# The conformer branch's layer norm by a 1/512 tile and a ScalarE root, with the convolution moved behind the u projection

## Chip, cores and metric

The program runs on all 8 cores of one Trainium2 chip. Each core works on one of the eight prompts and on 16 of the 128 sample sequences; there is no traffic between cores. The metric is the device time in microseconds of the slowest core.

## What is computed

A decoder trunk of four layers. Each layer computes x + rmsnorm(mixer(rmsnorm(x))). The layers with even index use a short gated convolution and a pooling mixer, those with odd index a chunked spatial gate (C) and a conformer convolution (D). The change touches D alone, cut here from the reference:

```python
def layer_norm(x, g, b):
    xf = x.astype(jnp.float32)
    mu = jnp.mean(xf, axis=-1, keepdims=True)
    xc = xf - mu
    y = xc * lax.rsqrt(jnp.mean(xc * xc, axis=-1, keepdims=True) + EPS)
    return (y * g.astype(jnp.float32) + b.astype(jnp.float32)).astype(x.dtype)

def conformer_conv_mixer(za, zb, zg, hist, dw_w, dw_b, ln_g, ln_b):
    glu = za * jax.nn.sigmoid(zb)
    y, new_hist = causal_depthwise_conv(glu, hist, dw_w)
    y = layer_norm(y + dw_b.astype(y.dtype), ln_g, ln_b)
    return jax.nn.silu(y) * jax.nn.silu(zg), new_hist
```

D_MODEL is 1024, a branch has 512 features, the prompt 2048 rows and a core's samples 16 x 8 = 128 rows.

## The kernel before

The work is 36 steps: 4 layers of 9 blocks. Blocks 0 to 3 and 5 to 8 hold 256 prompt rows each, block 4 the 128 sample rows. All five engines run a program written out by hand, in order; semaphores tie them together (`wait_ge` ahead of an instruction, `then_inc` behind it). No scheduler moves anything.

Activations stand with features on the partitions: a projected part is a PSUM unit of 128 x 1024 (4 groups of 128 features, each with 256 rows). Three such units rotate (`unit_table`, from the order in `PESEQ`): a part may be written once the part three places ahead in that order has been read.

TensorE in an odd prompt step (`odd` in `pe_program`): projections za and zb (`inproj`, 32 matmuls each, L309), the broadcast of the previous step's layer norm (`ln_bcast`, L362), gc, v (`v_rows`, L319), the two out projections of the previous step (`outproj`, L339), the depthwise convolution (`conv`, L404, 128 small matmuls), the first transpose of the next step's input (`h_turn`, L353), u, the column sums for the layer norm (`stats`, L416), the second transpose, gd, and the spatial mix (L450). A sample step has u and gd ahead of the convolution.

D's chain. ScalarE makes tanh(zb/2) (L588) and VectorE the gated product XE (L833). SyncE then issues 16 transfers (L1116) that lay XE out for the convolution. ScalarE adds the bias (L625, tile YN in BIG), VectorE casts it (L863, YBF) and ScalarE squares it (L629, YSQ). `stats` sums both over the features with a column of ones, 16 matmuls of one column. ScalarE scales the sums (L635), GpSimd works out 1/sd and mean/sd in five small instructions (`ln_scale`, L991 to L1001), VectorE puts both on diagonals (L870), and in the next step `ln_bcast` spreads them over the partitions, in float32. There VectorE, behind XE, multiplies and subtracts (`ln_rows`, L685 and L687), ScalarE applies gain, bias and silu (`ln_silu`, L521, four instructions) and VectorE multiplies by silu(gd) (`y_d`, L695). That product is what `outproj` waits for. Then follow, in the order of the engines, the batch statistics of v (L850), the next step's input norm, and for each out tile a square sum (L503), two GpSimd instructions and the row update (`post_rows`, L672 and L675).

The input projection of a step waits for both transposed tiles of its input, copied from PSUM by ScalarE (`h_evac`, L474).

## Time and profile before

| | us |
|---|---|
| median of 3 runs | 1251.95 (1248.86 to 1403.32) |
| the profiled execution, own time | 1253.79 |
| its span, slowest core (core 6) | 1252.7 |
| TensorE busy in it | 1116.1 (89%) |
| VectorE, ScalarE, GpSimd busy | 719.4, 478.0, 185.9 |
| mean granted TensorE clock, core 6 | 0.969 |

Busy time is the sum of the recorded instructions. An idle time is shown in brackets behind the instruction that came after it, with what released that instruction; "L339 <- DVE YB L695" reads: the out projection started when VectorE's `y_d` was done. TensorE's instructions overlap a little, so the length of a stretch of it is best read from one start to the next. Per engine, only what the longest chain runs through costs time.

### The profile page before, as it was taken

What the parts mean: (1) busy time and instruction counts of PE and PEld (TensorE: products, weight loads), DVE (VectorE), ACT (ScalarE), POOL (GpSimd) and SP (SyncE); (2) the same over time, 40 slices, a digit from 0 to 9 for tenths busy, and PEclk for the clock granted to TensorE, in tenths of its full rate; (3) what the DMA queues carried; (4) which work ended last, traced back from release to release, by engine and by line L of the source; (5) the groups of instructions that cost most, each with busy time, mean ns of one, the idle gap of its engine ahead of it and who ended that gap; (6) DMA issues with size and microseconds to landing.
All of it is one profiled execution on the core that took longest, in us unless ns stands there. A gap on an engine that the chain in (4) does not pass through costs nothing.

```text
span 1252.7 us, 28607 instructions; the slowest of 8 cores (1245.0 to 1252.7 us)
## 1 busy us (share of the span) xinstructions
PE 1116.1 (89%) x11128; PEld 860.3 (69%) x11164; DVE 719.4 (57%) x1059; ACT 478.0 (38%) x761; POOL 185.9 (15%) x388
## 2 busy tenths in 40 slices
PE   3599989999889978899889998999989997889994
PEld 2487777777767756777567787888767775677762
DVE  3367876774455543456466777677545554446554
ACT  2234334442344433344433443343334434244431
POOL 2022110112111011011211212011111110011100
PEclk9799999999999989999999999999989997999998
DMA  9967731239984355234699134122783244623221
GB/s 163 176 142 135 192 120 35 69 87 187 192 185 115 92 133 140 59 97 123 104 186 173 68 103 141 64 68 87 130 196 91 81 103 128 159 67 106 73 67 41
DMA packets 74757, 146.46 MB, mean 117 GB/s; under 512 B 10720, under 2 KB 44384, under 8 KB 74592
## 3 DMA queue, kind: packets, MB, share of 16 engines
q1 hardware_dynamic: 41056, 110.81, 29.6%
q0 software_dynamic: 33568, 33.82, 20.3%
q8 instruction: 90, 1.47, 0.5%
q14 instruction: 43, 0.35, 0.1%
HBM read 115.57 MB, written 40.50 MB: 125 GB/s over the span
## 4 chain that ended last, share of the span: by engine, by line
PE 63%; DVE 10%; DMA 9%; ACT 6%; issue 5%; SPq 5%; POOL 1%; DVEq 0%; ACTq 0%; POOLq 0%
PE U L309 40%; PE U L339 14%; PE U L404 5%; SPq L1116 4%; DMA RING<-w_in 3%; PE HT L353 2%; DMA BIG<-XEB 2%; ACT BIG L521 2%; DVE XEB L833 1%; ACT T L588 1%; DVE YB L695 1%; DMA BIG<-st_d 1%; DMA y_p<-XT 1%; DVE BIG L687 1%; DVE BIG L685 1%
## 5 line engine op out<-in xcount | busy, mean ns | idle before, releaser
L309 PE MATMUL U<-H,RING 128*128 128x256 bf16 (+1 forms) x6336 | 684.5, 269 | 11.6 <-DMA RING<-w_in 4.7
L309 PEld LDWEIGHTS U<-H,RING 128*128 128x128 bf16 x6336 | 592.3, 99 | 81.6 <-issue 14.1
L339 PE MATMUL U<-RING,YB 128*128 128x512 bf16 x1070 | 245.2, 388 | 40.4 <-DVE YB L695 39.5
L339 PEld LDWEIGHTS U<-RING,YB 128*128 128x128 bf16 x1088 | 107.3, 100 | 174.7 <-issue 59.2
L672 DVE SCALAR_TENSOR_TENSOR U<-U,SM,GPOST 128x1024 f32<-128x1024 f32 x68 | 87.8, 1291 | 62.7 <-POOL SM L973 62.0
L959 POOL TENSOR_SCALAR SM<-SM 128x2 f32<-128x2 f32 (+1 forms) x36 | 8.7, 243 | 727.4 <-ACT HB L486 727.4
L662 DVE SCALAR_TENSOR_TENSOR HB<-XT,SM,GPRE 128x1024 bf16<-128x1024 f32 x68 | 84.5, 1281 | 27.2 <-POOL SM L962 20.7
L503 ACT ACTIVATE T<-U 128x1024 bf16<-128x1024 f32 x68 | 69.5, 1022 | 70.1 <-PE U L339 69.7
L404 PE MATMUL U<-BIG,WP 128*32 128x256 bf16 (+1 forms) x2304 | 72.0, 288 | 26.0 <-DMA BIG<-XEB 22.2
L474 ACT ACTIVATE H<-HT 128x1024 bf16<-128x1024 bf16 x68 | 69.3, 1019 | 54.5 <-PE HT L353 54.5
L404 PEld LDWEIGHTS U<-BIG,WP 128*32 128x32 bf16 x2304 | 63.8, 103 | 36.9 <-issue 33.6
L675 DVE TENSOR_TENSOR XT<-XT,U 128x1024 f32<-128x1024 f32 x68 | 83.1, 1221 | 7.1
L486 ACT ACTIVATE HB<-XT 128x1024 bf16<-128x1024 f32 x68 | 70.9, 1044 | 24.3 <-DMA XT<-y_p 13.0
L353 PE MATMUL HT<-IDB,HB 128*128 128x128 bf16 x544 | 42.9, 223 | 37.3 <-DVE HB L662 32.8
L789 DVE SCALAR_TENSOR_TENSOR T<-BIG,PAR,T 128x256 f32<-128x256 f32 (+1 forms) x144 | 56.6, 465 | 28.6 <-ACT T L551 28.6
L833 DVE SCALAR_TENSOR_TENSOR XEB<-T,U 128x1024 bf16<-128x1024 f32 (+1 forms) x18 | 21.0, 1164 | 89.3 <-ACT T L588 89.3
L521 ACT ACTIVATE BIG<-BIG,PAR 128x256 f32<-128x256 f32 (+1 forms) x72 | 36.5, 577 | 80.0 <-DVE BIG L687 80.0
L319 PE MATMUL U<-RING,H 128*128 128x512 bf16 x254 | 59.3, 386 | 8.1 <-DVE T L839 7.3
L353 PEld LDWEIGHTS HT<-IDB,HB 128*128 128x128 bf16 x544 | 33.9, 99 | 47.1 <-issue 44.0
L551 ACT ACTIVATE T<-BIG,PAR 128x256 f32<-128x256 f32 (+1 forms) x72 | 29.8, 485 | 77.8 <-DVE BIG L775 77.8
L588 ACT ACTIVATE T<-U 128x1024 f32<-128x1024 f32 (+1 forms) x18 | 17.5, 974 | 108.3 <-PE U L309 108.3
L625 ACT ACTIVATE BIG<-U,PAR 128x256 f32<-128x256 f32 (+1 forms) x72 | 27.4, 463 | 63.9 <-PE U L404 63.9
(90 smaller groups left out, 883.2 us busy)
## 6 DMA issues: line engine op xcount, KB each, us to landing
y_p<-XT SPq DMA_DIRECT2D x64, 512.0 KB, 3.5
RING<-w_in POOLq DMA_DIRECT2D x24, 1024.0 KB, 26.3
XT<-y_p SPq DMA_DIRECT2D x48, 512.0 KB, 5.0
BIG<-XEB SPq DMA_DIRECT2D x256, 71.8 KB, 2.1
XT<-xp SPq DMA_DIRECT2D x16, 512.0 KB, 5.9
RING<-w_out POOLq DMA_DIRECT2D x8, 1024.0 KB, 39.2
BIG<-XEB SPq DMA_DIRECT2D x32, 152.0 KB, 3.5
GPRE<-norm_pre SPq DMA_DIRECT2D x4, 512.0 KB, 7.1
```

Source lines behind the costliest of these rows:

```text
L309: ins = pe.matmul(u4(st, name)[:, g, :], lhsT=RING[:, slot(st, c), k, g * 128:(g + 1) * 128], rhs=H[:, st.si % 2, k, 0:st.n], start=(k == ...
L319: ins = pe.matmul(un(st, "v")[:, ti * 512:(ti + 1) * 512], lhsT=H[:, st.si % 2, k, ti * 128:(ti + 1) * 128], rhs=RING[:, slot(st, 3), k, : ...
L339: ins = pe.matmul(un(st, name)[:, hf * 512:(hf + 1) * 512], lhsT=YB[:, k, ti * 128:(ti + 1) * 128], rhs=RING[:, slot(st, 6 + hf), k, :], s ...
L353: ins = pe.transpose(out=HT[:, k, :], in_=HB[:, ti, k * 128:(k + 1) * 128], identity=IDB[:, :])
L404: ins = pe.matmul(u4(st, "conv")[32 * j:32 * j + 32, J, :], lhsT=WP4[:, m_, q, :], rhs=rhs, start=(m_ == 0), stop=(m_ == 7), tile_position ...
L474: return a.activation(out=out, in_=in_, func=AF.Copy)
L486: a.activation(out=HB[:, ti, :], in_=XT[:, q % NX, :], func=AF.Square, scale=1.0 / 32.0, accum_out=MSP[:, ti:ti + 1]).then_inc(*S.msp.up(( ...
L503: a.activation(out=YSQ[:, :], in_=un(st, "out%d" % ti), func=AF.Square, scale=1.0 / 32.0, accum_out=MSO[:, ti:ti + 1]).then_inc(*S.mso.up( ...
L521: ins = a.activation(out=YN[:, g, :], in_=YN[:, g, :], func=AF.Silu, scale=CLG[:, st.i, g:g + 1], bias=CLB[:, st.i, g:g + 1])
L662: v.scalar_tensor_tensor(out=HB[:, ti, :], in0=XT[:, q % NX, :], scalar=RSP[:, ti:ti + 1], in1=GPRE[:, :], op0=ALU.mult, op1=ALU.mult).the ...
L672: v.scalar_tensor_tensor(out=o, in0=o, scalar=RSO[:, ti:ti + 1], in1=GPOST[:, :], op0=ALU.mult, op1=ALU.mult).then_inc(*S.og.up((st.si, ti)))
L675: v.tensor_tensor(out=x, in0=x, in1=o, op=ALU.add).then_inc(*S.xn.up((st.si, ti)))
```

## The change

The layer norm's sums become matmuls with a 128 x 128 bf16 tile of 1/512 (MEANB), whose result stands on all partitions at once: `ln_mean` gives the mean, VectorE subtracts it (`ln_center`), ScalarE squares the centred value (`ln_square`), `ln_var` gives the variance, ScalarE takes its root (`ln_dev`, Sqrt into the new tile RST), VectorE takes the reciprocal of it and multiplies (`ln_scale`). GpSimd's five instructions, the diagonals, the float32 broadcast and ScalarE's scaling go. In a prompt step the convolution stands behind u, `ln_mean` and the second transpose behind gd. The variance stands in the next step behind its first projection. Of a sample step both sums stand in the next step, behind the first and the second projection. The signals and small tiles follow; nothing else changes. The core of the diff:

```diff
-         "odd": ("za", "zb", "gc", "v", "O0", "O1", "conv", "u", "gd", "mix"),
+         "odd": ("za", "zb", "gc", "v", "O0", "O1", "u", "conv", "gd", "mix"),
          "odd samples": ("za", "zb", "gc", "v", "O0", "O1", "u", "gd", "conv", "mix")}
...
-    ONESB = sb("ONESB", [128, 1], BF16)
+    MEANB = sb("MEANB", [128, 128], BF16)
     PAR = sb("PAR", [128, 88])
-    DG = sb("DG", [128, 4, 128])
+    RST = sb("RST", [128, 256])
...
+    EPSC = SM[:, 18:19]
...
-        def ln_bcast(st):
-            if st is None or st.par == 0:
-                return
-            pe.wait_ge(*S.ldg.at(st.si))
-            for j in range(2):
-                for ti in range(st.nt):
-                    ins = pe.matmul(ML[:, j * 256 + ti * 128:j * 256 + (ti + 1) * 128], lhsT=ONESF[:, :],
-                                    rhs=DG[:, 2 * j + ti, :], start=True, stop=True)
-            ins.then_inc(*S.lnb.up(st.si))
-
         def even(st):
             inproj(st, 0)
+            if st.prev is not None and st.prev.par == 1:
+                ln_var(st.prev)
             inproj(st, 1)
-            ln_bcast(st.prev)
...
-        def stats(st):
+        def ln_mean(st):
+
             pe.wait_ge(*S.ybf.at(st.si))
+            if st.prev.par == 1:
+                pe.wait_ge(*S.yc.at(st.prev.si))
+            for g in range(4):
+                ins = pe.matmul(ML[:, 0:st.n], lhsT=MEANB[:, :], rhs=g4(st, YBF)[:, g, :], start=(g == 0), stop=(g == 3))
+            ins.then_inc(*S.lnm.up(st.si))
+
+        def ln_var(st):
+
             pe.wait_ge(*S.ysq.at(st.si))
             if st.prev.par == 1:
-                pe.wait_ge(*S.yn.at((st.prev.si, 1)))
-            for ti in range(st.nt):
-                for j, src in enumerate((YBF, YSQ)):
-                    for g in range(4):
-                        ins = pe.matmul(ML[:, 2 * j + ti:2 * j + ti + 1], lhsT=g4(st, src)[:, g, ti * 128:(ti + 1) * 128],
-                                        rhs=ONESB[:, :], start=(g == 0), stop=(g == 3))
-            ins.then_inc(*S.lns.up(st.si))
+                pe.wait_ge(*S.rst.at(st.prev.si))
+            for g in range(4):
+                ins = pe.matmul(ML[:, 256:256 + st.n], lhsT=MEANB[:, :], rhs=g4(st, YSQ)[:, g, :], start=(g == 0), stop=(g == 3))
+            ins.then_inc(*S.lnv.up(st.si))
 
         def odd(st):
             inproj(st, 0)
+            if st.prev.kind == "s":
+                ln_mean(st.prev)
+            elif st.prev.par == 1:
+                ln_var(st.prev)
             inproj(st, 1)
-            ln_bcast(st.prev)
+            if st.prev.kind == "s":
+                ln_var(st.prev)
             inproj(st, 2)
             v_rows(st)
             outproj(st.prev, 0)
             outproj(st.prev, 1)
             if st.kind == "p":
+                inproj(st, 4)
                 conv(st)
                 h_turn(st.nx, 0)
-                inproj(st, 4)
-                stats(st)
+                inproj(st, 5)
+                ln_mean(st)
                 h_turn(st.nx, 1)
-                inproj(st, 5)
             else:
                 inproj(st, 4)
                 inproj(st, 5)
                 conv(st)
                 h_turn(st.nx, 0)
-                stats(st)
                 h_turn(st.nx, 1)
...
-        ln_bcast(steps[-1])
+        ln_var(steps[-1])
...
+        def ln_square(st):
+            a.wait_ge(*S.yc.at(st.si))
+            a.wait_ge(*S.mso.at((st.prev.si, st.prev.nt - 1)))
+            a.activation(out=g4(st, YSQ), in_=yn4(st), func=AF.Square).then_inc(*S.ysq.up(st.si))
+
+        def ln_dev(st):
+
+            a.wait_ge(*S.lnv.at(st.si))
+            if st.prev.par == 1:
+                a.wait_ge(*S.yn.at(st.prev.si))
+            a.activation(out=RST[:, 0:st.n], in_=ML[:, 256:256 + st.n], func=AF.Sqrt, bias=EPSC[:, :]).then_inc(*S.dev.up(st.si))
+
         def ln_silu(st):
-            if st is None or st.par == 0:
-                return
             YN = yn4(st)
-            a.wait_ge(*S.yn.at((st.si, 1)))
+            a.wait_ge(*S.yn.at(st.si))
             for g in range(4):
                 ins = a.activation(out=YN[:, g, :], in_=YN[:, g, :], func=AF.Silu, scale=CLG[:, st.i, g:g + 1],
...
             copy(PX[:, :, :, 15:E], v4(st, u4(st, "p"))).then_inc(*S.px.up(st.si))
+            if st.prev is not None and st.prev.par == 1:
+                ln_dev(st.prev)
...
             copy(g4(st, T0), u4(st, "c")).then_inc(*S.zc.up(st.si))
-            ln_silu(st.prev)
+            if st.prev is not None and st.prev.par == 1:
+                ln_silu(st.prev)
...
+            if st.prev.kind == "s":
+                ln_square(st.prev)
+            elif st.prev.par == 1:
+                ln_dev(st.prev)
             a.wait_ge(*S.pp.at((st.si, "zb")))
+            if st.prev.par == 1:
+                a.wait_ge(*S.lnv.at(st.prev.si))
             a.wait_ge(*(S.xe if st.prev.par == 1 else S.yb).at(st.prev.si))
             if st.prev.par == 1 and st.prev.kind == "s":
                 a.wait_ge(*S.cdf.at(st.prev.si))
             a.activation(out=g4(st, T6), in_=u4(st, "zb"), func=AF.Tanh, scale=0.5).then_inc(*S.th.up(st.si))
-            ln_silu(st.prev)
+            if st.prev.kind == "s":
+                ln_dev(st.prev)
+            if st.prev.par == 1:
+                ln_silu(st.prev)
...
             ins.then_inc(*S.yn0.up(st.si))
-            a.wait_ge(*S.yn0.at(st.si))
-            a.wait_ge(*S.mso.at((st.prev.si, st.prev.nt - 1)))
-            a.activation(out=g4(st, YSQ), in_=YN, func=AF.Square).then_inc(*S.ysq.up(st.si))
             h_evac(st.nx, 0)
-            a.wait_ge(*S.lns.at(st.si))
-            if st.prev.par == 1:
-                a.wait_ge(*S.lrs.at(st.prev.si))
-            k = 3 - st.nt
-            a.activation(out=LST[:, 0:4:k], in_=ML[:, 0:4:k], func=AF.Identity, scale=1.0 / 512).then_inc(*S.lst.up(st.si))
             h_evac(st.nx, 1)
             if st.kind == "p":
                 gd_silu(st)
+                ln_square(st)
...
+        ln_dev(steps[-1])
         ln_silu(steps[-1])
...
-        def ln_rows(st):
-            if st is None or st.par == 0:
-                return
+        def ln_center(st):
             YN = yn4(st)
-            rb = ML[:, 0:st.n].unsqueeze(1).broadcast_to([128, 4, st.n])
-            mb = ML[:, 256:256 + st.n].unsqueeze(1).broadcast_to([128, 4, st.n])
-            v.wait_ge(*S.lnb.at(st.si))
+            v.wait_ge(*S.lnm.at(st.si))
+            v.wait_ge(*S.yn0.at(st.si))
+            v.wait_ge(*S.ybf.at(st.si))
+            v.tensor_tensor(out=YN, in0=YN, in1=ML[:, 0:st.n].unsqueeze(1).broadcast_to([128, 4, st.n]),
+                            op=ALU.subtract).then_inc(*S.yc.up(st.si))
+
+        def ln_scale(st):
+            YN = yn4(st)
+            v.wait_ge(*S.dev.at(st.si))
+            v.reciprocal(out=RST[:, 0:st.n], in_=RST[:, 0:st.n]).then_inc(*S.rst.up(st.si))
+            v.wait_ge(*S.rst.at(st.si))
             v.wait_ge(*S.ysq.at(st.si))
-            v.tensor_tensor(out=YN, in0=YN, in1=rb, op=ALU.mult).then_inc(*S.yn.up((st.si, 0)))
-            v.wait_ge(*S.yn.at((st.si, 0)))
-            v.tensor_tensor(out=YN, in0=YN, in1=mb, op=ALU.subtract).then_inc(*S.yn.up((st.si, 1)))
+            v.tensor_tensor(out=YN, in0=YN, in1=RST[:, 0:st.n].unsqueeze(1).broadcast_to([128, 4, st.n]),
+                            op=ALU.mult).then_inc(*S.yn.up(st.si))
 
         def y_d(st):
-            if st is None or st.par == 0:
-                return
             v.wait_ge(*S.yn1.at(st.si))
             v.wait_ge(*S.sgd.at(st.si))
             y_free(st)
...
             v.tensor_tensor(out=A2[:, 1:4, :, 3:E], in0=A1[:, 1:4, :, 3:E], in1=A1[:, 1:4, :, 1:E - 2], op=ALU.add).then_inc(
                 *S.a2.up((st.si, 0)))
+            if st.prev is not None and st.prev.par == 1:
+                ln_scale(st.prev)
...
-            ln_rows(st.prev)
-            y_d(st.prev)
+            if st.prev is not None and st.prev.par == 1:
+                y_d(st.prev)
...
+            if st.prev.kind == "s":
+                ln_center(st.prev)
+            elif st.prev.par == 1:
+                ln_scale(st.prev)
...
             v.wait_ge(*S.xe.at(st.si))
             if st.kind == "p":
                 v.tensor_copy(out=GH[:, :, :], in_=XE[:, :, 0, T:T + 30]).then_inc(*S.gh.up(st.si))
-            ln_rows(st.prev)
-            y_d(st.prev)
+            if st.prev.kind == "s":
+                ln_scale(st.prev)
+            if st.prev.par == 1:
+                y_d(st.prev)
...
             if st.kind == "s":
                 gate(st)
-            v.wait_ge(*S.yn0.at(st.si))
-            v.tensor_copy(out=g4(st, YBF), in_=yn4(st)).then_inc(*S.ybf.up(st.si))
-            if st.kind == "p":
+                v.wait_ge(*S.yn0.at(st.si))
+                v.tensor_copy(out=g4(st, YBF), in_=yn4(st)).then_inc(*S.ybf.up(st.si))
+            else:
                 gate(st)
-            v.wait_ge(*S.lrs.at(st.si))
-            if st.prev.par == 1:
-                v.wait_ge(*S.lnb.at(st.prev.si))
-            k = 3 - st.nt
-            v.tensor_tensor(out=DG[:, 0:4:k, :], in0=IDENT[:, :].unsqueeze(1).broadcast_to([128, 2 * st.nt, 128]),
-                            in1=LRS[:, 0:4:k].unsqueeze(2).broadcast_to([128, 2 * st.nt, 128]), op=ALU.mult).then_inc(
-                *S.ldg.up(st.si))
+                v.wait_ge(*S.yn0.at(st.si))
+                v.tensor_copy(out=g4(st, YBF), in_=yn4(st)).then_inc(*S.ybf.up(st.si))
+                ln_center(st)
             v.wait_ge(*S.pp.at((st.si, "mix")))
...
+        v.memset(EPSC[:, :], EPS)
+        v.memset(MEANB[:, :], 1.0 / 512)
...
-        ln_rows(steps[-1])
+        ln_scale(steps[-1])
...
             p.tensor_tensor(out=RS[:, 0:nt], in0=VE[:, 0:nt], in1=MHALF[:, 0:nt], op=ALU.pow).then_inc(*S.rs.up(st.si))
-
-        def ln_scale(st):
...
-            p.wait_ge(*S.lt.at((st.si, 2)))
-            p.tensor_tensor(out=LRS[:, 0:nt], in0=LW[:, 0:nt], in1=MHALF[:, 0:nt], op=ALU.pow).then_inc(*S.lt.up((st.si, 3)))
-            p.wait_ge(*S.lt.at((st.si, 3)))
-            p.tensor_tensor(out=LRS[:, 2:2 + nt], in0=LST[:, 0:nt], in1=LRS[:, 0:nt], op=ALU.mult).then_inc(*S.lrs.up(st.si))
 
...
             if st.ends:
                 load_chunk(n0 + 4)
-            if st.par == 1:
-                ln_scale(st)
             if st.ends:
                 load_chunk(n0 + 5)
```

The places that it moves, for one odd prompt step behind another. First TensorE before, behind the out projections. L404 is the convolution, L353 the transposes, L309 an input projection (here u), L416 the sums (`stats`):

```order
L404 MATMUL U<-BIG,WP 32x256 [waits s_nt,s_rv]
L404 MATMUL U<-BIG,WP 32x256 x127
L353 MATMUL HT<-IDB,HB 128x128 [waits s_h,s_hev]
L353 MATMUL HT<-IDB,HB 128x128 x7
L309 MATMUL U<-H,RING 128x256 [waits s_xn]
L309 MATMUL U<-H,RING 128x256 x31
L416 MATMUL ML<-ONESB,T 128x1 [waits s_ybf,s_ysq,s_yn]
L416 MATMUL ML<-ONESB,T 128x1 x15
L353 MATMUL HT<-IDB,HB 128x128 [waits s_h,s_hev]
L353 MATMUL HT<-IDB,HB 128x128 x7
```

And after, from the same place (L305 is now an input projection, L391 the convolution, L349 the transposes, L401 `ln_mean`):

```order
L305 MATMUL U<-H,RING 128x256 [waits s_nt]
L305 MATMUL U<-H,RING 128x256 x31
L391 MATMUL U<-BIG,WP 32x256 [waits s_xn,s_rv]
L391 MATMUL U<-BIG,WP 32x256 x127
L349 MATMUL HT<-IDB,HB 128x128 [waits s_h,s_hev]
L349 MATMUL HT<-IDB,HB 128x128 x7
L305 MATMUL U<-H,RING 128x256 [waits s_xn]
L305 MATMUL U<-H,RING 128x256 x31
L401 MATMUL ML<-T,MEANB 128x256 [waits s_ybf,s_yc]
L401 MATMUL ML<-T,MEANB 128x256 x3
L349 MATMUL HT<-IDB,HB 128x128 [waits s_h,s_hev]
```

The first projection behind the out projections is u, which waits for v to be read (s_nt); the convolution now waits for the first out tile's row update (s_xn). One projection, gd, lies ahead of `ln_mean` and the second transpose.

ScalarE at the start of an odd step before (L573 silu of gd, L588 tanh, L521 the silu of the layer norm, L594 silu of gc):

```order
L474 ACTIVATE H<-HT 128x8x128 [waits s_ht]
L573 ACTIVATE BIG<-U 128x1024 [waits s_pp,s_yd]
L588 ACTIVATE T<-U 128x1024 [waits s_pp,s_xe]
L521 ACTIVATE BIG<-BIG,PAR 128x256 [waits s_yn]
L521 ACTIVATE BIG<-BIG,PAR 128x256 x3
L594 ACTIVATE T<-U 128x1024 [waits s_pp,s_ym]
```

And after (L515 `ln_square`, L522 `ln_dev`, L604 tanh, L528 silu):

```order
L471 ACTIVATE H<-HT 128x8x128 [waits s_ht]
L583 ACTIVATE BIG<-U 128x1024 [waits s_pp,s_yd]
L515 ACTIVATE T<-BIG 128x1024 [waits s_yc,s_mso]
L522 ACTIVATE RST<-ML,SM 128x256 [waits s_lnv,s_yn]
L604 ACTIVATE T<-U 128x1024 [waits s_pp,s_lnv,s_xe]
L528 ACTIVATE BIG<-BIG,PAR 128x256 [waits s_yn]
L528 ACTIVATE BIG<-BIG,PAR 128x256 x3
L613 ACTIVATE T<-U 128x1024 [waits s_pp,s_ym]
```

Square and root stand between silu of gd and tanh, and the square that stood ahead of the first copy of the transposed input is gone from there.

VectorE before, from the gate (L813) through the mix (L881, L889), XE (L833), the two layer norm passes and `y_d` (L695):

```order
L813 TENSOR_TENSOR T<-U,T 128x1024 [waits s_pp,s_sgc]
L870 TENSOR_TENSOR DG<-IDENT,SM 128x512 [waits s_lrs,s_lnb]
L881 SCALAR_TENSOR_TENSOR T<-U,PAR,BIAS 128x256 [waits s_pp]
L881 SCALAR_TENSOR_TENSOR T<-U,PAR,BIAS 128x256 x3
L889 TENSOR_TENSOR YB<-T 128x1024 [waits s_mt,s_gm,s_pp]
L827 COPY XEB<-PH 128x4x30 [waits s_rv,s_gh]
L833 SCALAR_TENSOR_TENSOR XEB<-T,U 128x4x256 [waits s_th,s_pp]
L845 COPY PH<-XEB 128x120 [waits s_xe]
L685 TENSOR_TENSOR BIG<-BIG,ML 128x1024 [waits s_lnb,s_ysq]
L687 TENSOR_TENSOR BIG<-BIG,ML 128x1024 [waits s_yn]
L695 TENSOR_TENSOR YB<-BIG 128x1024 [waits s_yn1,s_sgd,s_pp]
```

And after (L695 is now `ln_center`, L701 and L704 `ln_scale`, L855 XE, L711 `y_d`):

```order
L831 TENSOR_TENSOR T<-U,T 128x1024 [waits s_pp,s_sgc]
L891 CAST T<-BIG 128x1024 [waits s_yn0]
L695 TENSOR_TENSOR BIG<-BIG,ML 128x1024 [waits s_lnm,s_yn0,s_ybf]
L901 SCALAR_TENSOR_TENSOR T<-U,PAR,BIAS 128x256 [waits s_pp]
L901 SCALAR_TENSOR_TENSOR T<-U,PAR,BIAS 128x256 x3
L909 TENSOR_TENSOR YB<-T 128x1024 [waits s_mt,s_gm,s_pp]
L701 RECIPROCAL RST<-RST 128x256 [waits s_dev]
L704 TENSOR_TENSOR BIG<-BIG,RST 128x1024 [waits s_rst,s_ysq]
L849 COPY XEB<-PH 128x4x30 [waits s_rv,s_gh]
L855 SCALAR_TENSOR_TENSOR XEB<-T,U 128x4x256 [waits s_th,s_pp]
L867 COPY PH<-XEB 128x120 [waits s_xe]
L711 TENSOR_TENSOR YB<-BIG 128x1024 [waits s_yn1,s_sgd,s_pp]
```

One pass over the data moved ahead of the mix, the other one, with the reciprocal, ahead of XE.

## Rows read from the trace of the kernel before

**Rows 1.** Waits of TensorE over the span: total us, times, longest us.
```profile
PE U L339 <- DVE YB L695: 39.5, 16, 9.1
...
PE U L404 <- DMA BIG<-XEB: 22.2, 6, 5.3
```

**Rows 2.** Timeline of TensorE, one odd prompt step: start us, us taken, engine, line, work.
```profile
371.18 7.15 PE L309 MATMUL U<-H,RING 128*128 128x256 bf16 x64
378.16 1.06 PE L362 MATMUL ML<-DG,ONESF 128*128 128x128 f32 x8
379.06 3.66 PE L309 MATMUL U<-H,RING 128*128 128x256 bf16 x32
...
387.61 7.07 PE L339 MATMUL U<-RING,YB 128*128 128x512 bf16 x32 [1.45 <-DVE YB L695]
394.61 3.71 PE L404 MATMUL U<-BIG,WP 128*32 128x256 bf16 x128
...
402.20 0.54 PE L416 MATMUL ML<-ONESB,T 128*128 128x1 bf16 x16
402.60 0.61 PE L353 MATMUL HT<-IDB,HB 128*128 128x128 bf16 x8
...
406.54 0.61 PE L450 MATMUL U<-WMT,DVN 128*128 128x128 bf16 x8
406.98 1.26 PE L309 MATMUL U<-H,RING 128*128 128x256 bf16 x10
```

**Rows 3.** Timeline of ScalarE and VectorE, the same step.
```profile
378.48 1.02 ACT L588 ACTIVATE T<-U 128x1024 f32<-128x1024 f32 x1 [6.41 <-PE U L309]
...
379.68 1.22 DVE L833 SCALAR_TENSOR_TENSOR XEB<-T,U 128x1024 bf16<-128x1024 f32 x1 [4.99 <-ACT T L588]
...
383.82 2.07 ACT L521 ACTIVATE BIG<-BIG,PAR 128x256 f32<-128x256 f32 x4 [4.32 <-DVE BIG L687]
...
386.13 1.23 DVE L695 TENSOR_TENSOR YB<-BIG 128x1024 bf16<-128x1024 f32 x1 [2.41 <-ACT BIG L521]
...
396.80 1.22 DVE L675 TENSOR_TENSOR XT<-XT,U 128x1024 f32<-128x1024 f32 x1
```

**Rows 4.** Timeline of ScalarE at the program's start.
```profile
6.75 1.28 ACT L486 ACT_TABLE_LOAD   x1 [6.75 <-DMA XT<-xp]
8.05 1.06 ACT L486 ACTIVATE HB<-XT 128x1024 bf16<-128x1024 f32 x1
```

**Rows 5.** Timeline of TensorE, three convolutions that wait for their transfer.
```profile
316.90 5.35 PE L404 MATMUL U<-BIG,WP 128*32 128x256 bf16 x128 [4.54 <-DMA BIG<-XEB]
...
505.06 5.32 PE L404 MATMUL U<-BIG,WP 128*32 128x256 bf16 x128 [4.27 <-DMA BIG<-XEB]
...
618.02 5.16 PE L404 MATMUL U<-BIG,WP 128*32 128x256 bf16 x128 [3.60 <-DMA BIG<-XEB]
```

**Rows 6.** Stretch of the second: us; PE, PEld, DVE, ACT, POOL busy; PEclk; DMA share; GB/s.
```profile
505.00:510.00 5.00, 4.94 (x124) 4.42 (x128) 2.51 (x2) 0.00 (x0) 0.40 (x1) 0.66 0.19 79
```

**Rows 7.** Timeline of TensorE, sample step and the next one's start.
```profile
458.35 9.87 PE L339 MATMUL U<-RING,YB 128*128 128x512 bf16 x32 [5.11 <-DVE YB L695]
...
479.06 0.61 PE L353 MATMUL HT<-IDB,HB 128*128 128x128 bf16 x8 [0.47 <-ACT H L474]
...
481.04 1.18 PE L309 MATMUL U<-H,RING 128*128 128x256 bf16 x5 [1.15 <-ACT H L474]
```

**Rows 8.** Timeline of TensorE, first even step behind an odd one.
```profile
651.11 8.54 PE L339 MATMUL U<-RING,YB 128*128 128x512 bf16 x31 [4.23 <-DVE YB L695]
```

**Rows 9.** Timeline of TensorE, the program's last out projections.
```profile
1236.14 8.22 PE L339 MATMUL U<-RING,YB 128*128 128x512 bf16 x31 [9.08 <-DVE YB L695]
```

**Rows 10.** Groups of instructions by form: busy us, mean ns, idle before.
```profile
L999 POOL TENSOR_TENSOR SM<-SM 128x2 f32<-128x2 f32 x16 | 11.2, 700 | 2.4
...
L736 DVE TENSOR_TENSOR BIG<-BIG 128x256 f32<-128x256 f32 x16 | 6.8, 425 | 1.7
...
L991 POOL TENSOR_TENSOR SM<-SM 128x2 f32<-128x2 f32 x16 | 3.1, 194 | 107.6 <-ACT SM L635 107.5
```

27 lines of the change are left out of this document (5 added, 22 removed).

## The prediction

> **What bounds the kernel now.** I read the page's busy shares first: TensorE has instructions in flight for 89% of the span, so time goes where TensorE is busy or waits. Second its waits [rows 1]: 39.5 us for `y_d`, the last link of the layer norm (16 times, once 9.1), and 22.2 us for the transfer in front of the convolution (6 times, longest 5.3). Third the timeline of one odd prompt step [rows 2]. Its period, za to za, is 406.98 - 371.18 = 35.80 us; inside it are the float32 broadcast (378.16 to 379.06, 0.90), the sums (402.20 to 402.60, 0.40) and one wait for `y_d` of 1.45. All else is projections, convolution and transposes, and the change leaves their number alone. A matmul of 256 columns costs 6.98 / 64 = 0.109 us there. Fourth, the other engines in that step [rows 3]: what decides is not how long they are busy but when tanh, XE and `y_d` are ready.
>
> **The ordinary step** (an odd prompt step behind an odd prompt step: blocks 1, 2, 3, 6, 7, 8 of two layers, 12 in all).
> - Removed: 0.90 + 0.40 + the 1.45 of `y_d` = 2.75 us. GpSimd's five instructions and the diagonals lay beside TensorE's work and save nothing by themselves.
> - Added on TensorE: two sums of 4 matmuls of 256 columns, 4 x 0.109 = 0.44 each, 0.88.
> - Added at the step's end: the second transpose now has only the mix behind it, and the next za waits for ScalarE's copy of it. The sample step has this order today and shows that wait [rows 7]: transposes at 479.06, next za at 481.04, 1.98 us. Transposes and mix fill 0.44 each of it (406.98 - 406.54 for the mix, and the same again for the transposes), leaving 1.10.
> - Added at tanh. Nothing in the trace shows how ScalarE changes its table. It loads one once, at its first instruction [rows 4]: 1.28 us, begun only when the awaited tile had landed, and the activation starts 0.02 later. None follows, so Square, Copy, Silu and Tanh share a table; whether Sqrt does is not shown. Ends: no load, or one ahead of Sqrt and one back, 1.28 each, both behind the waits of their instruction. I take two, as a root is of another kind than the rest. The first lies beside zb: variance at 3.49 + 0.44 = 3.9 us after za's start, load to 5.5, root (a quarter of L521's 2.07 [rows 3]) to 6.1. The second stands between "zb is done" and tanh. Today tanh begins 378.48 - 378.16 = 0.32 after zb; so zb ends at 7.42, load 7.74 to 9.02, tanh to 10.06, XE (1.22, handover 0.18) to 11.46, and v, which takes za's unit and therefore waits for XE, starts at 11.7 (handover 0.25: 386.13 + 1.23 to 387.61) and not at 7.42 + 3.49 = 10.91. That is 0.80 of waiting.
> - `y_d` is early: root 6.1, reciprocal 1.5 (below) to 7.8, product to 9.1, silu behind tanh 10.1 to 12.2, `y_d` by 13.5. The out projection can start at 11.7 + 3.5 = 15.2. The wait is gone.
> - Added 0.88 + 1.10 + 0.80 = 2.78 against 2.75: zero. In these steps the change trades one gap for two. Block 3, in either layer, has a sample step behind it with one input tile, whose only transpose comes early: the 1.10 falls away, -2.2 us in all.
>
> The Trainium skill (ScalarE: Activation LUTs, What ACT_TABLE_LOAD costs) puts a drain of about 1.38 us beside a load of 1.28, 2.66 for a switch; our trace agrees with the load and shows 0.02 between it and its activation, though behind an idle engine [rows 4]. By that rule each tanh is 1.38 later, which is rival 2.
>
> **The reciprocal** (128 x 256) has no counterpart on VectorE. Low end 0.42, what an addition of that form takes; high end from GpSimd, where a power takes 700 ns and a product of the same two columns 194: 3.6 times, so 1.5 us [rows 10]. A division is nearer to the power; I take 1.5. An ordinary step does not notice, since VectorE is free until tanh is done.
>
> The same skill (VectorE: DVE Perf Modes, First, the fixed hardware budget) says that Reciprocal divides iteratively with a repeat count of 8; as an estimate from that, eight times an element's time would be about 2.1 us, and the sum would rise by some 3 us to 1234.
>
> **The convolution behind u.** Six convolutions wait for their transfer [rows 5]; three shown, 12.4 us, the other three 9.8, of which the longest is 5.3 [rows 1], so about 3.4 and 1.1 remain. After such a wait the convolution itself takes 5.3 us and not 3.7, as the granted clock is 0.66 in that stretch, so partly at the lower of the two levels, 1.2 GHz [rows 6], right behind the idle time. u is 3.5 us of work that needs no transfer. Wait, convolution and u together:
> - Block 0 of layer 1: 4.54 + 5.35 + 3.5 = 13.4; after, 4.54 (u inside it) + 3.7 = 8.2. Less the 1.10 of the step's end (no layer norm comes before it): -4.1. Layer 3, with 5.3: -4.1.
> - Block 5: 4.27 + 5.32 + 3.5 = 13.1; after, a new wait of 1.7, 3.5 and 3.7 = 8.9; less 1.1: -3.1. Layer 3, with 3.4: -2.2. The new wait: the sample's norm is worked off wholly in this step, and ScalarE's two loads now lie in a row with it: variance at about 9.2 after za (its first projections run at the lower clock), tanh, load, root 12.2, reciprocal half as long 13.1, product 13.9, load, silu 16.8, `y_d` 17.6, where v ends at 16.1.
> - Block 8 of layer 1: the transfer lands 0.6 later, as XE does, and what is won before it is lost in waiting; from there 5.16 + 3.5 = 8.7 becomes 0.6 + 3.7 = 4.3; less 1.1: -3.3.
> - The short one: -1.1.
> Sum -17.9. What the reordering can spoil: the convolution takes the unit of the first out tile and waits for its row update. Today that ends at 398.02 [rows 3], 10.4 us after the out projection's start; the convolution's turn is at 7.0 + 3.5 = 10.5. The batch statistics of v start later against that start (no `y_d` ahead of them, but v is later), yet GpSimd no longer serves the next step's input scale just ahead of theirs; I get 10.2. It fits, by little.
>
> **The other places.**
> - Sample steps. Between the history copy and `y_d` stand today tanh 0.6, two products 1.4 and two passes 2.4, 4.4; after, load 1.28, root 0.5, reciprocal 1.5, one pass 1.2, 4.5. Even; the convolution's end saves about 0.6 each, since the square no longer precedes the first copy: -1.1 with rounding.
> - The even step behind layer 1 waits 4.23 [rows 8], as the two passes stand behind VectorE's pooling. The scaling now stands in its middle and `y_d` directly behind it: a wait of about 1 remains, and the 8.54 us of out projection become 7.07: -4.6.
> - The end. Nothing hides the chain there. Today 9.08 of wait [rows 9] + mix 0.44 + broadcast 1.1 = 10.6 from gd to the out projection. After: sum 0.4, handover 0.3, pass 1.2, square 1.2, sum 0.6, load 1.6, root 0.5, reciprocal 1.6, pass 1.3, load 1.4, silu 2.1, `y_d` 1.4, handover 0.3 = 13.9: +3.3.
>
> **Sum.** 0 - 2.2 - 17.9 - 1.1 - 4.6 + 3.3 = -22.5 against the profiled execution's own 1253.8 us: 1231. That execution is 1.9 us above the median of the runs shown, well inside their scatter, so I leave it.
>
> **Rivals.**
> 1. The loads cost nothing on the path (Sqrt in the same table, or loads done in idle time). For: ScalarE is idle 6.4 us before tanh [rows 3]. Against: the one load seen began behind its wait [rows 4]. Then the 0.80 goes in 12 steps (-9.6) and block 5 loses 1.3 less twice: 1219.
> 2. A switch is dearer than its load. It ends on the other side: each microsecond on it delays tanh, XE and v. With 1.38 more: 12 x 1.38 = 16.6 at v, and at the serial places 2.8 (samples) + 5.5 (block 5) + 1.4 (even) + 2.8 (end) = 12.5, sum 29: 1260. It decides from a switch of about 2.35 us on, where 29 / 1.38 = 21 us per us eats the 22.5. Against: 0.02 us between load and activation.
> 3. The row update of the first out tile comes after the convolution's turn. For: a margin of 0.1. With 1 us in 14 prompt steps: 1245.
> 4. The cover doesn't arise: the transfer is issued later or lands later and the six waits stay. For: XE, which starts the transfer, is 0.6 later wherever a layer norm comes before it. Then -17.9 goes: 1249.
>
> **How the numbers follow.** Forecast 0.50 (1224 to 1238), rival 1 0.17, rival 2 0.10, rival 3 0.13, rival 4 0.10. The reciprocal's low end gives 1226. The range reaches from rival 1 to rival 4: 1217 to 1249, with the most of rival 2 outside. A measurement of this kernel can tell about 2% from no change; 2% faster is below 1227, which takes rival 1 and a third of the forecast: 0.33. Slower by over 2%, above 1277, needs rival 2 beyond its price: 0.05. Between them 0.62.
>
> **What would show each step.** Some 36 more table loads of 1.28 us, each behind a wait; a wait of v for XE of 0.8 and of za for ScalarE's copy of 1.1 in the timeline of an ordinary step, none for `y_d`; a period near 35.8; convolution waits of some 3 us in sum for the transfer instead of 22.2, and granted clock 1.00 under them; the reciprocal at 1.5 us. I am wrong if the ordinary step's period moves by over half a microsecond, if the convolution waits for a row update, or if the transfer waits stay.

## The result

The changed kernel takes 1240.1 us in the median of its runs, the kernel before 1250.75 beside it on the same chip: ratio 0.9914, 95% interval 0.9891 to 0.9936, so about 10.8 us less. The profiled execution took 1238.9 us (span 1237.8, on core 7), 14.9 less than the profiled one of before. Some executions of either kernel take up to some 160 us longer, as cores of one die show a lower granted clock in them (two of the seven here and one beside them); the ratios here and below are of the others. The time lies in the range and 9 us above the forecast of 1231: the direction held, and about half to two thirds of the size arrived, depending on which of the two comparisons is taken.

The busy times of the page: TensorE 1108.1 us, VectorE 735.8, ScalarE 526.1, GpSimd 159.4. ScalarE has 48 us more than before, of which 46 are table loads, GpSimd 27 less.

TensorE's waits over the span (in total, times, longest), to be held against [rows 1]:

```profile
PE U L335 <- DVE YB L711: 17.2, 4, 10.3
PE U L305 <- ACT H L471: 15.6, 16, 1.3
PE U L315 <- DVE T L861: 15.5, 4, 7.3
...
PE U L315 <- DVE XEB L855: 5.7, 10, 0.6
PE U L391 <- DMA BIG<-XEB: 5.4, 2, 3.9
```

Before, v waited for the last product of za in the two sample steps alone:

```profile
PE U L319 <- DVE T L839: 7.3, 2, 4.5
```

The wait for `y_d` fell from 39.5 us in 16 places to 17.2 in 4, the one for the transfer from 22.2 in 6 to 5.4 in 2. New are a wait of the next step's first projection for ScalarE's copy of the transposed input (16 times, about 1.0) and a wait of v for XE (10 times, about 0.57). In the sample steps the wait for `y_d` (5.11 in [rows 7]) is gone, but the one of v ahead of it grew, so the row of L861 doubled to 15.5. Two old gaps were closed, then, and two new ones opened, and in the sample steps one only moved.

One ordinary step of TensorE after the change (start, us taken, engine, line, work, idle before it in brackets), to be held against [rows 2]:

```profile
365.19 3.65 PE L305 MATMUL U<-H,RING 128*128 128x256 bf16 x32 [0.93 <-ACT H L471]
368.68 0.60 PE L410 MATMUL ML<-T,MEANB 128*128 128x256 bf16 x4
369.12 7.15 PE L305 MATMUL U<-H,RING 128*128 128x256 bf16 x64
376.83 3.61 PE L315 MATMUL U<-RING,H 128*128 128x512 bf16 x16 [0.56 <-DVE XEB L855]
380.28 7.07 PE L335 MATMUL U<-RING,YB 128*128 128x512 bf16 x32
...
390.78 3.70 PE L391 MATMUL U<-BIG,WP 128*32 128x256 bf16 x128
...
399.24 0.61 PE L447 MATMUL U<-WMT,DVN 128*128 128x128 bf16 x8
400.78 1.47 PE L305 MATMUL U<-H,RING 128*128 128x256 bf16 x12 [0.93 <-ACT H L471]
```

From za to za it is 400.78 - 365.19 = 35.59 us, against 35.80. Read by starts, v is 376.83 - 369.12 - 6.98 = 0.73 late and za 400.78 - 399.24 - 0.44 = 1.10.

ScalarE and VectorE in the same step, to be held against [rows 3]:

```profile
369.42 1.28 ACT L522 ACT_TABLE_LOAD   x1 [2.62 <-PE ML L410]
370.71 0.47 ACT L522 ACTIVATE RST<-ML,SM 128x256 f32<-128x256 f32 x1
372.97 1.28 ACT L604 ACT_TABLE_LOAD   x1 [1.78 <-PE U L305]
374.26 1.02 ACT L604 ACTIVATE T<-U 128x1024 f32<-128x1024 f32 x1
```

```profile
371.29 1.75 DVE L701 RECIPROCAL RST<-RST 128x256 f32<-128x256 f32 x1 [3.41 <-ACT RST L522]
...
375.46 1.23 DVE L855 SCALAR_TENSOR_TENSOR XEB<-T,U 128x1024 bf16<-128x1024 f32 x1 [0.91 <-ACT T L604]
```

Both loads stand where they cost: ScalarE is idle for 2.62 and 1.78 us ahead of them, and each begins only when what its instruction awaits is there. The groups of the whole span (busy us, mean ns, idle before) count 36 of them beside the one at the start:

```profile
L522 ACT ACT_TABLE_LOAD x18 | 23.1, 1283 | 33.0 <-PE ML L410 32.9
L604 ACT ACT_TABLE_LOAD x14 | 18.0, 1283 | 21.5 <-PE U L305 21.4
L528 ACT ACT_TABLE_LOAD x4 | 5.1, 1283 | 9.2 <-DVE BIG L704 9.2
```

Where the time of the whole program went shows in the lengths of the steps, from the first za to the next step's, as a mean over the eight cores of the two profiled executions (over cores, since one core's stretches of lower clock move a step by some us). Behind them is what the prediction gave.

| place | before | after | difference | predicted |
|---|---|---|---|---|
| block 0, layers 1 and 3 | 41.5, 39.9 | 37.3, 36.7 | -4.2, -3.2 | -4.1, -4.1 |
| block 1, layer 1 | 38.6 | 37.3 | -1.3 | -1.1 |
| seven ordinary steps of blocks 1, 2, 6, 7 | 35.8 to 35.9 | 35.6 to 35.9 | -1.1 in all | 0 |
| block 3, both | 35.4, 35.4 | 34.1, 34.1 | -2.6 in all | -2.2 |
| block 4 (samples), both | 38.4, 38.5 | 37.9, 36.7 | -2.3 in all | -1.1 |
| block 5, layers 1 and 3 | 37.6, 37.3 | 35.9, 36.4 | -1.7, -0.9 | -3.1, -2.2 |
| block 8, layer 1 | 40.1 | 40.8 | +0.7 | -3.3 |
| first step of layer 2 (even) | 36.3 | 33.7 | -2.6 | -4.6 |
| block 8 of layer 3 and the end | 62.6 | 65.8 | +3.2 | +3.3 |

With -1.3 in the other steps of layers 0 and 2 this makes -17.5; with 0.3 less ahead of the first za the spans' mean fell from 1249.8 to 1232.1, by 17.8. The slowest core fell by only 14.9, as the cores lie further apart now (1221.2 to 1237.8, before 1245.0 to 1252.7).

### The profile page after: what moved, and what is told of

It is laid out like the page before. It is cut to its first block, busy times and chain, and to the rows that moved or that the text cites. A ratio compares the mean times of both kernels' runs of the same rounds, so it can differ in the third digit from the quotient of the medians.

```text
span 1237.8 us, 27990 instructions; the slowest of 8 cores (1221.2 to 1237.8 us)
## 1 busy us (share of the span) xinstructions
PE 1108.1 (90%) x10900; PEld 846.7 (68%) x10900; DVE 735.8 (59%) x1060; ACT 526.1 (43%) x797; POOL 159.4 (13%) x298
## 4 chain that ended last, share of the span: by engine, by line
PE 68%; DMA 8%; DVE 8%; ACT 8%; issue 4%; POOL 2%; SPq 2%; ACTq 0%; DVEq 0%; POOLq 0%
PE U L305 41%; PE U L335 14%; PE U L391 5%; PE U L315 4%; DMA RING<-w_in 3%; PE HT L349 2%; DVE U L685 2%; SPq L1118 2%; DMA y_p<-XT 2%; ACT H L471 1%; DVE XEB L855 1%; ACT L604 1%; DVE XT L688 1%; DMA BIG<-XEB 1%; ACT T L604 1%
## 5 line engine op out<-in xcount | busy, mean ns | idle before, releaser
L305 PE MATMUL U<-H,RING 128*128 128x256 bf16 (+1 forms) x6336 | 685.7, 269 | 29.3 <-ACT H L471 15.6
L305 PEld LDWEIGHTS U<-H,RING 128*128 128x128 bf16 x6336 | 592.3, 99 | 106.6 <-issue 35.6
L335 PE MATMUL U<-RING,YB 128*128 128x512 bf16 x1088 | 246.7, 386 | 17.2 <-DVE YB L711 17.2
L688 DVE TENSOR_TENSOR XT<-XT,U 128x1024 f32<-128x1024 f32 x68 | 83.1, 1222 | 7.1
L315 PE MATMUL U<-RING,H 128*128 128x512 bf16 x272 | 65.0, 393 | 21.2 <-DVE T L861 15.5
L483 ACT ACTIVATE HB<-XT 128x1024 bf16<-128x1024 f32 x68 | 71.0, 1045 | 21.5 <-DMA XT<-y_p 10.8
L391 PE MATMUL U<-BIG,WP 128*32 128x256 bf16 (+1 forms) x2304 | 65.5, 271 | 12.1 <-DVE XT L688 6.4
L349 PE MATMUL HT<-IDB,HB 128*128 128x128 bf16 x544 | 43.0, 224 | 36.4 <-DVE HB L675 31.5
L391 PEld LDWEIGHTS U<-BIG,WP 128*32 128x32 bf16 x2304 | 58.9, 97 | 17.9 <-issue 16.2
L349 PEld LDWEIGHTS HT<-IDB,HB 128*128 128x128 bf16 x544 | 34.9, 100 | 46.6 <-issue 43.1
L315 PEld LDWEIGHTS U<-RING,H 128*128 128x128 bf16 x272 | 26.3, 100 | 54.3 <-issue 27.8
L701 DVE RECIPROCAL RST<-RST 128x256 f32<-128x256 f32 (+1 forms) x18 | 29.9, 1664 | 52.7 <-ACT RST L522 52.7
L628 ACT ACTIVATE DVN<-U,SM 128x512 bf16<-128x512 f32 x32 | 23.2, 776 | 65.5 <-DVE SM L879 65.5
## 6 DMA issues: line engine op xcount, KB each, us to landing
RING<-w_out POOLq DMA_DIRECT2D x8, 1024.0 KB, 37.6
```

The costliest lines, as they stand in the source:

```text
L305: ins = pe.matmul(u4(st, name)[:, g, :], lhsT=RING[:, slot(st, c), k, g * 128:(g + 1) * 128], rhs=H[:, st.si % 2, k, 0:st.n], start=(k == ...
L315: ins = pe.matmul(un(st, "v")[:, ti * 512:(ti + 1) * 512], lhsT=H[:, st.si % 2, k, ti * 128:(ti + 1) * 128], rhs=RING[:, slot(st, 3), k, : ...
L335: ins = pe.matmul(un(st, name)[:, hf * 512:(hf + 1) * 512], lhsT=YB[:, k, ti * 128:(ti + 1) * 128], rhs=RING[:, slot(st, 6 + hf), k, :], s ...
L349: ins = pe.transpose(out=HT[:, k, :], in_=HB[:, ti, k * 128:(k + 1) * 128], identity=IDB[:, :])
L391: ins = pe.matmul(u4(st, "conv")[32 * j:32 * j + 32, J, :], lhsT=WP4[:, m_, q, :], rhs=rhs, start=(m_ == 0), stop=(m_ == 7), tile_position ...
L483: a.activation(out=HB[:, ti, :], in_=XT[:, q % NX, :], func=AF.Square, scale=1.0 / 32.0, accum_out=MSP[:, ti:ti + 1]).then_inc(*S.msp.up(( ...
```

## The experiments

Each ratio is of the kernel's time to that of the kernel before, measured on the same chip, with its 95% interval. "Step" is the ordinary step, za to za. Each starts from the changed kernel unless the text says otherwise.

### One half alone: the convolution

The kernel before, with the order of the prompt step alone changed: convolution behind u, sums and second transpose behind gd, the old norm kept. The order of the units (`PESEQ`) follows, here and in the next experiment; that line is not shown.

```diff
             if st.kind == "p":
+                inproj(st, 4)
                 conv(st)
                 h_turn(st.nx, 0)
-                inproj(st, 4)
+                inproj(st, 5)
                 stats(st)
                 h_turn(st.nx, 1)
-                inproj(st, 5)
```

> The kernel before with only the new order of TensorE in an odd prompt step (u, convolution, transpose, gd, sums, transpose); the layer norm stays as it was. Theory A (the order is two things: a cover for the transfer and a hand-over at the step's end): transfer waits fall from 22 us to under 8, -5 us of wait, slow convolution and u in each of the five steps that waited long, -22 to -27 in sum; each of 14 prompt steps gains a wait of 1.0 of the next za for ScalarE's copy, +14; period of an ordinary step 36.8; in sum -8 to -13, ratio 0.990 to 0.994. Theory B (all of the change's gain is the cover and the hand-over is free): -22 or more, ratio 0.982 or less, period 35.8.

Measured: 1253.75 us, ratio 1.0004 (0.9988 to 1.002). The transfer waits went, down to 1.3 us on the profiled core, and block 5 of layer 1 took 33.4 us there, against 38.0 on the profiled core of before; but the ordinary step grew to 37.1, where 35.8 stood. In the timeline of TensorE both gaps stand side by side:

```profile
404.42 7.15 PE L309 MATMUL U<-H,RING 128*128 128x256 bf16 x64 [0.92 <-ACT H L474]
```

The hand-over of the transposed input is new, and the wait of 1.45 us for `y_d` is still there. By starts the hand-over costs 1.09 (404.42 - 402.89, less 0.44 for the mix), and 0.17 more stands in front of the convolution. As means over the cores, blocks 0 and 5 of both layers and block 1 gain 13.8 us; seven ordinary steps lose 9.1, the end 2.9, and block 8 of layer 1 another 0.9. The mechanism of theory A held, its sum did not: the half is worth nothing by itself.

### The other half alone: the norm

The changed kernel with the convolution ahead of u again, and the second transpose ahead of gd. On VectorE the gate goes behind the cast and `ln_center` with it, which is not shown either.

```diff
             if st.kind == "p":
-                inproj(st, 4)
                 conv(st)
                 h_turn(st.nx, 0)
-                inproj(st, 5)
+                inproj(st, 4)
                 ln_mean(st)
                 h_turn(st.nx, 1)
+                inproj(st, 5)
```

> The changed kernel with the convolution ahead of u again and the second transpose ahead of gd, so the new layer norm alone. Theory A (the norm half gains by itself: broadcast, sums and y_d's wait go, 2.75 us, and 0.88 of sums and 0.57 of v's wait for XE come): period of an ordinary step 34.5, 12 times -1.3 = -16; +5 at the program's end, +2 in each block 5, transfer waits stay at 20 us or more; in sum about -9, ratio 0.991 to 0.995. Theory B (the table loads eat what the norm half saves, and the gain is the cover's): period 35.5 or more, ratio 1.000 or above.

Measured: 1250.86 us, ratio 1.0000 (0.9986 to 1.0015). The step came to 35.5, not to theory A's 34.5, and the ratio to theory B's 1.000, but by another cause than theory B's. The wait for `y_d` is gone from the ordinary step, and the transfer, which used to land under it, is waited for in its place, now in 15 steps and for 32.6 us in all:

```profile
432.43 3.70 PE L391 MATMUL U<-BIG,WP 128*32 128x256 bf16 x128 [1.11 <-DMA BIG<-XEB]
```

As means over the cores the two sample steps win 5.6 us and seven ordinary steps 2.1, and blocks 1 and 8 of layer 1 lose 6.5 and the end 3.9.

So each half alone gives nothing (1.0004, 1.0000) and both together 0.9914. The norm takes the y_d wait out and needs the convolution out of the transfer's way; the convolution's move opens the hand-over and needs something that pays for it.

### No root, and so no table loads

The changed kernel with Identity in place of Sqrt. The root is left out of the computation; everything else is there.

```diff
-            a.activation(out=RST[:, 0:st.n], in_=ML[:, 256:256 + st.n], func=AF.Sqrt, bias=EPSC[:, :]).then_inc(*S.dev.up(st.si))
+            a.activation(out=RST[:, 0:st.n], in_=ML[:, 256:256 + st.n], func=AF.Identity, bias=EPSC[:, :]).then_inc(*S.dev.up(st.si))
```

> The changed kernel with Identity in place of Sqrt, so the root of the variance is left out and ScalarE never switches its table; the reciprocal stays. Theory A (the two loads are on the path wherever v or y_d is waited for): one table load instead of 37; v's wait for XE of 0.57 gone from the ordinary step (period 35.0), 12 times; 2.6 less in each sample step's wait for v, 2.6 in each block 5, 2.6 at the end; in sum -18 to -22 against the changed kernel, ratio to the kernel before about 0.975. Theory B (the reciprocal of 1.75 us ahead of XE on VectorE holds the chain, the loads lie beside it): the wait of 0.57 stays, -5 at most, ratio 0.987 or more.

Measured: 1219.84 us, ratio 0.9741 (0.9721 to 0.9761). The step is 34.9 and v no longer waits, as theory A expected. The 36 loads cost 1.7% of the time, some 21 us for 46 us of loading.

### The loads ahead of the waits

The changed kernel, with a root of one column ahead of the wait for the variance, and a tanh of one column right behind the root, each into a spare column. Nothing is left out; the loads, one of which each of these brings with it, now happen while ScalarE is idle.

```diff
         def ln_dev(st):
 
+            a.activation(out=SM[:, 20:21], in_=EPSC[:, :], func=AF.Sqrt)
             a.wait_ge(*S.lnv.at(st.si))
...
+            a.activation(out=SM[:, 21:22], in_=EPSC[:, :], func=AF.Tanh)
```

> The changed kernel with a Sqrt of one column ahead of the wait for the variance and a Tanh of one column behind the root, so that both table loads happen while ScalarE waits anyway. Theory A (the loads cost only because they stand behind waits): 37 loads as before, v's wait for XE of 0.57 gone from the ordinary step (35.0 instead of 35.6; 12 of them, -7), y_d's wait in block 5 shorter by 1.3 each, the even step's by 1.3, the end's by 1.9, the sample step unchanged as its history copy stands ahead; in sum -12 against the changed kernel, ratio to the kernel before 0.980 to 0.984. Theory B (a load ahead of a wait is no cheaper, since the engine must be empty for it or each load is taken when its instruction comes): 35.6 stays, ratio 0.990 or more.

Measured: 1222.27 us, ratio 0.9758 (0.9733 to 0.9783), better than expected, and not to be told from the kernel without loads. ScalarE's timeline in an ordinary step:

```profile
367.69 1.28 ACT L519 ACT_TABLE_LOAD   x1
...
370.31 0.47 ACT L523 ACTIVATE RST<-ML,SM 128x256 f32<-128x256 f32 x1 [1.12 <-PE ML L410]
370.80 1.28 ACT L524 ACT_TABLE_LOAD   x1
...
373.86 1.02 ACT L606 ACTIVATE T<-U 128x1024 f32<-128x1024 f32 x1 [1.56 <-PE U L305]
```

There are as many loads as before, 36 beside the first, but the root and tanh now follow their waits directly. Here the cost of a load was its place, not its length.

### The hand-over

The changed kernel, with the second transpose ahead of the last 8 of gd's 32 matmuls, so that ScalarE's copy lies beside them.

```diff
-        def inproj(st, c):
+        def inproj(st, c, turned=None):
...
             for g in range(4):
+                if g == 3 and turned is not None:
+                    h_turn(turned, 1)
...
-                inproj(st, 5)
+                inproj(st, 5, st.nx)
                 ln_mean(st)
-                h_turn(st.nx, 1)
```

> The changed kernel with the second transpose ahead of gd's last group of eight matmuls; nothing else. Theory A (the wait of the next za for ScalarE's copy is the distance of the second transpose from za): 0.93 goes from each of 14 steps, at most 0.3 of it comes back as a wait of the transpose for the first copy; period 34.7 to 34.9; -9 to -13 against the changed kernel, ratio to the kernel before 0.981 to 0.984. Theory B (ScalarE is late anyway, as bias and first copy stand ahead): the wait moves into gd and the period stays within 0.2 of 35.6, ratio 0.990.

Measured: 1225.33 us, ratio 0.9796 (0.9766 to 0.9826); the step is 34.5, which is 35.6 less the 1.1 of the hand-over. That is a little better than theory A expected (34.7 to 34.9, ratio 0.981 to 0.984).

### Both

The loads ahead of the waits and the second transpose inside gd, with nothing left out.

> Both repairs, the loads taken early and the second transpose inside gd. Theory A (independent gaps of the same step): period of an ordinary step 33.9 to 34.1, their savings add, ratio 0.969 to 0.973. Theory B (with both gaps gone the transfer or the row update of the first out tile becomes the bound, as the convolution's turn comes earlier against XE): a wait of the convolution of 0.3 to 0.6 in each ordinary step, period 34.4, ratio 0.975 to 0.978.

Measured: 1208.6 us, ratio 0.9662 (0.9643 to 0.9682), faster than both kernels by more than 2%. The step is 33.8, the two gains of 0.7 and 1.1 added up; theory A had expected 33.9 to 34.1 and a ratio of 0.969 to 0.973. In the timeline of TensorE neither v nor za waits any more:

```profile
364.02 3.66 PE L307 MATMUL U<-H,RING 128*128 128x256 bf16 x32
...
367.95 7.15 PE L307 MATMUL U<-H,RING 128*128 128x256 bf16 x64
375.15 3.40 PE L317 MATMUL U<-RING,H 128*128 128x512 bf16 x15
378.39 7.07 PE L337 MATMUL U<-RING,YB 128*128 128x512 bf16 x32
```

### No reciprocal

The changed kernel with a copy in its place. The division is left out of the computation: the centred value is multiplied by the deviation.

```diff
-            v.reciprocal(out=RST[:, 0:st.n], in_=RST[:, 0:st.n]).then_inc(*S.rst.up(st.si))
+            v.tensor_copy(out=RST[:, 0:st.n], in_=RST[:, 0:st.n]).then_inc(*S.rst.up(st.si))
```

> The changed kernel with a copy in place of the reciprocal, so that it multiplies by the deviation instead of dividing; the table loads stay. Theory A (the reciprocal's 1.75 us is on the path only where the chain is serial): period of an ordinary step stays 35.6; each sample step -1.4, block 5 -0.7, even step -1.4, end -1.4; in sum -7, ratio to the kernel before 0.985 to 0.987. Theory B (it also delays XE in ordinary steps): v's wait of 0.57 gone 12 times, ratio 0.980 or less.

Measured: 1229.43 us, ratio 0.983 (0.9815 to 0.9845), a little more than theory A expected. The ordinary step stays at 35.6, so the reciprocal is not on the path there, as predicted; the first step of layer 2 is 32.2 instead of 33.6 on core 7, 1.4 less. The rest lies at the other serial places: as means over the cores the two sample steps give 3.1 us, the two blocks 5 2.5, the end 2.1 and block 8 of layer 1 1.5.

### Block 8 of layer 1: the weights

The step that should have won 3.3 us lost 0.7. TensorE's timeline there, after the change, to be held against the third of [rows 5]:

```profile
603.10 3.65 PE L305 MATMUL U<-H,RING 128*128 128x256 bf16 x32 [0.68 <-ACT DVN L628]
610.66 5.34 PE L391 MATMUL U<-BIG,WP 128*32 128x256 bf16 x128 [3.91 <-DMA BIG<-XEB]
```

With u ahead of it the convolution still waits 3.91. The out projections of this step start here, before and after:

```profile
607.36 7.07 PE L339 MATMUL U<-RING,YB 128*128 128x512 bf16 x32 [1.70 <-DVE YB L695]
```

```profile
595.35 7.07 PE L335 MATMUL U<-RING,YB 128*128 128x512 bf16 x32
```

So the convolution starts 610.66 - 595.35 = 15.3 us behind them, where it started 618.02 - 607.36 = 10.7 behind them before. Of these 4.6 us more, 3.2 are the out projections' own: without the wait for `y_d` they start 3.7 us behind the first transfer's issue and no longer 6.9. The rest is the transfer's. As means over the cores its first issue stands 11.6 us behind za instead of 9.8, and the last of its 16 parts lands 17.8 us behind the first issue instead of 16.1. GpSimd issues four weight chunks of layer 2 in this step, and SyncE the transfers of XE. The first two chunks on GpSimd, and the first of the next input's squares on ScalarE, before:

```profile
609.83 1.87 POOL L950 DMA_DIRECT2D RING<-w_in  x2
```

```profile
606.45 1.04 ACT L486 ACTIVATE HB<-XT 128x1024 bf16<-128x1024 f32 x1
```

The same two after:

```profile
596.31 1.83 POOL L971 DMA_DIRECT2D RING<-w_in  x2
```

```profile
592.93 1.04 ACT L483 ACTIVATE HB<-XT 128x1024 bf16<-128x1024 f32 x1
```

And SyncE's first transfers of XE, before and after (start, us taken, for a run of issues cut by the window):

```profile
600.47 5.83 SPq L1116 DMA_DIRECT2D BIG<-XEB  x8
```

```profile
591.64 8.75 SPq L1118 DMA_DIRECT2D BIG<-XEB  x11
```

The chunks followed 9.4 us behind the first transfer, and now follow 4.7 behind it. On GpSimd they stand behind the next input's scale, which needs ScalarE's squares, and these stand behind the layer norm's silu: the silu is no longer kept waiting by VectorE's two passes, so the squares come 1.3 us behind the first transfer instead of 6.0, and with them all that waits. A first try held the chunks back with a wait for the transfer:

```diff
             if st.ends:
+                if st.par == 1 and st.nx is not None:
+                    p.wait_ge(*S.rv.at(st.si))
                 for c in range(4):
                     load_chunk(n0 + c)
```

> The changed kernel with the four weight chunks that GpSimd issues in block 8 of layer 1 held until the convolution's transfer has landed there. Theory A (block 8 keeps its transfer wait because these chunks now start 4.7 us after the transfer's first issue instead of 9.4 and share its DMA engines): the 16 transfers land in about 2 us, the wait of up to 4 and the slow convolution go, block 8 takes 36 to 37 us instead of 40 to 42; the following even steps may wait for chunks that come 8 us later; in sum -2 to -5 against the changed kernel. Theory B (the transfer is late because XE is): block 8 stays at 40 or more.

Measured: 1247.22 us, ratio 0.9968 (0.9941 to 0.9996). Block 8 of layer 1 took 47.3 us on the profiled core. The hold also held what GpSimd has queued behind it, the scale of v's norm, and u then waited 8.7 us for v. So it told nothing of the transfers. The second try puts the chunks behind that work, with no wait:

```diff
             if st.ends:
-                for c in range(4):
+                for c in range(4 if st.par == 0 else 0):
                     load_chunk(n0 + c)
             if st.par == 1:
                 v_scale(st)
             post(st.prev, 0)
             post(st.prev, 1)
+            if st.ends and st.par == 1:
+                for c in range(4):
+                    load_chunk(n0 + c)
```

> The changed kernel, with one thing moved: in block 8 of layer 1 GpSimd issues the four weight chunks of layer 2 behind its work for v's norm and for the row update, and so some 10 us later, with nothing of the norms queued behind them (e7_weights_held had held v's norm back behind them, so it told nothing of the transfers). Theory A (the transfer in the convolution's way lands late because the four chunks are now issued 4.7 us after the transfers' first issue, and fill the DMA engines ahead of the transfers' end): the median landing of these transfers falls from 6.5 us to 2 to 3, the convolution of block 8 no longer waits (3.9 before on core 7), block 8 of layer 1 takes 38 to 39.5 instead of 42.2; the chunks land later, which may give up to 2.5 us back in layer 2's first step (33.6 before, 35.9 in the kernel before the change). Ratio to the kernel before 0.987 to 0.991. Rival B (the transfer is late for another reason, the issue on SyncE or the number of rows): landing stays at 6 or so and block 8 at 41 to 42; ratio 0.991 to 0.993.

Measured: 1232.72 us, ratio 0.9837 (0.9823 to 0.9852), a little better than expected. Block 8 of layer 1 is 36.5 as a mean over the cores, where 40.8 stood, and layer 2's first step 34.1, where 33.7 stood. The DMA issues of the stretch around that step (KB each, median us from issue to landing), before, after, and here:

```profile
BIG<-XEB SPq DMA_DIRECT2D x16, 71.8 KB, 2.1
```

```profile
BIG<-XEB SPq DMA_DIRECT2D x16, 71.8 KB, 6.5
```

```profile
BIG<-XEB SPq DMA_DIRECT2D x16, 71.8 KB, 2.1
```

TensorE's timeline of this kernel there:

```profile
602.45 3.66 PE L305 MATMUL U<-H,RING 128*128 128x256 bf16 x32
606.31 3.71 PE L391 MATMUL U<-BIG,WP 128*32 128x256 bf16 x128 [0.20 <-DVE XT L688]
```

As a mean over the cores the last part now lands 12.4 us behind the first issue: 5.3 sooner than in the changed kernel, from the same point, and 3.6 sooner than in the kernel before, where the chunks had been in the way too, only less. So the four chunks made the transfer late, and one move of their issue is worth 4.3 us in that step. A part of that is GpSimd's own work, which no longer stands behind the issues: u's wait of 0.68 is gone as well. The cores also lie closer together (1221.7 to 1230.6).

### All three

The loads ahead of the waits, the transpose inside gd, and the chunks behind GpSimd's work.

> e6_early_and_turn (ratio 0.9662) with the weight chunks of block 8 in layer 1 behind GpSimd's norm work, as in e9_weights_behind. On the profiled core of e6_early_and_turn that block had taken 36.7 us, so it had little of the transfer wait there, on other cores it had more. Theory A of e9_weights_behind: 0 to 4 us off the slowest core, ratio 0.963 to 0.967. Rival: the later chunks cost layer 2's first step as much, ratio 0.966 to 0.969.

Measured: 1208.31 us, ratio 0.9635 (0.9618 to 0.9652). The interval overlaps that of the kernel without the third edit (0.9643 to 0.9682), so what the chunks are worth here in the whole time is not told apart from nothing. In the step itself it shows: block 8 of layer 1 took 36.9 us as a mean over the cores without the third edit, and takes 34.9 with it. On the profiled core without the edit, where the block took 37.6 and not the 36.7 named above, the chunks follow 5.2 us behind the first transfer, the median landing is 4.4 us, and the convolution waits 2.69 us but then takes 3.70 and not 5.34.

### Can the convolution's move pay without the new norm?

The first kernel (convolution moved, old norm), and the second transpose inside gd as well.

> The kernel before with the convolution behind u, as in e1_conv_behind_u (1.0004), and in addition the second transposition ahead of the last eight products of the second decay projection, as in e4_turn_in_gd. The norm is the old one. Theory A (the move of the convolution does take 1.1 us of transfer waits and 0.4 off every ordinary step, and in e1_conv_behind_u lost it to the new hand-over wait of 0.92 us between the second transposition and the next projection, and 1.3 to 1.45 at the projection for the second half): ordinary step 36.1 to 36.3 instead of 37.1, ratio 0.982 to 0.988 against e1's 1.0004. Rival B (the wait for the multiplied rows takes up all that the hand-over gives back, since VectorE's chain and not TensorE sets the step): ordinary step 36.9 to 37.1, ratio 0.998 to 1.001.

Measured: 1268.59 us, ratio 1.0124 (1.0108 to 1.014). Neither theory held: the step grew to 38.2 us. TensorE's and ScalarE's timeline show why:

```profile
403.21 0.61 PE L355 MATMUL HT<-IDB,HB 128*128 128x128 bf16 x8 [0.82 <-ACT H L475]
...
406.58 7.15 PE L311 MATMUL U<-H,RING 128*128 128x256 bf16 x64 [1.04 <-ACT H L475]
```

```profile
401.09 1.06 ACT L630 ACTIVATE T<-BIG 128x1024 bf16<-128x1024 f32 x1
402.06 1.01 ACT L475 ACTIVATE H<-HT 128x1024 bf16<-128x1024 bf16 x1
405.22 0.17 ACT L636 ACTIVATE SM<-ML 128x4 f32<-128x4 f32 x1 [2.15 <-PE ML L418]
405.31 1.02 ACT L475 ACTIVATE H<-HT 128x1024 bf16<-128x1024 bf16 x1
```

With the old norm two of its operations stand in ScalarE's queue ahead of the copies: the square ahead of the first (L630), and the copy of the sums ahead of the second (L636), and that one waits for sums which TensorE now makes after the transpose. TensorE's order was changed and ScalarE's was not. The last kernel mends that:

```diff
+            if st.kind == "p":
+                h_evac(st.nx, 0)
             a.wait_ge(*S.yn0.at(st.si))
             a.wait_ge(*S.mso.at((st.prev.si, st.prev.nt - 1)))
             a.activation(out=g4(st, YSQ), in_=YN, func=AF.Square).then_inc(*S.ysq.up(st.si))
-            h_evac(st.nx, 0)
+            if st.kind == "p":
+                h_evac(st.nx, 1)
+            else:
+                h_evac(st.nx, 0)
             a.wait_ge(*S.lns.at(st.si))
...
-            h_evac(st.nx, 1)
+            if st.kind == "s":
+                h_evac(st.nx, 1)
```

> e10_conv_and_turn (ratio 1.0124, ordinary step 38.2) with ScalarE's queue put in the same order as TensorE's: the copies of the two turned halves stand ahead of the square of the convolution and of the copy of the statistics sums, in the ordinary steps. Theory A (in e10_conv_and_turn the second transposition waited 0.82 us for the copy of the first half, which stands behind the bias and the square of 1.06 on ScalarE, and the next projection waited 1.04 us for the copy of the second half, which stands behind the copy of the sums, which in turn waits for TensorE's sums that now come after the transposition; with the order mended both waits go, and the move of the convolution pays by itself): ordinary step 36.1 to 36.4, ratio 0.985 to 0.992. Rival B (the multiplied rows are late by what TensorE gains, the wait of 1.44 us at the projection for them grows to 2.3 or more): ordinary step 37.0 to 37.3, ratio 0.997 to 1.002.

Measured: ratio 0.9917 (0.9891 to 0.9942), profiled execution 1238.35 us, step 36.0. Both waits are gone, the one for `y_d` stayed at 1.45. So the move of the convolution pays without the new norm, as much as the whole change does (0.9914), once the hand-over doesn't take it back. Its ordinary step is still 0.2 longer than before; the gain is the cover's, in blocks 0, 1 and 5.

## Why the prediction held, and where it missed

- **Ordinary step: right.** Predicted 0, measured -0.2. The terms: sums 0.88 predicted and 0.88 measured; hand-over 1.10 and 1.10 (by starts); v's wait 0.80 and 0.73; no wait for `y_d`. The 0.2 is in the wait that went: the prediction took its idle time, 1.45, and by starts it was 387.61 - 379.06 less 3.49 for gc and 3.45 for v, 1.61. The halves confirm that the step trades gaps: 37.1 with the move alone, 35.5 with the norm alone, 35.6 with both.
- **Table loads: right in number, length and place.** 36 loads of 1.283 us, behind the waits. Rival 1 would have needed one table for all, or loads in idle time; rival 2 a switch dearer than its load: between load and root lie 0.01 us, and between load and tanh 0.01 as well. The Trainium skill (ScalarE: Activation LUTs, What ACT_TABLE_LOAD costs) adds a drain of about 1.38 us to each load. The trace agrees with the load of 1283 ns; with the loads early, the load at 370.80 starts 0.02 us behind the end of the root (370.31 + 0.47), and in the stretch of the changed kernel the activation follows the load at once. The measurement decides against adding the drain here.
- **The cover of the convolution: right in size in three of its six places, and partly by luck.** Block 0 of layer 1 and block 1 came as worked out, block 0 of layer 3 with 0.9 less; the blocks 5 and 8 follow below. The waits were those of core 6, and in block 0 of layer 3 its 5.3 us are 4.5 as a mean over the cores. What is left in block 0 is not the transfer, as forecast, but the row update of the first out tile:

```profile
317.99 3.70 PE L391 MATMUL U<-BIG,WP 128*32 128x256 bf16 x128 [1.40 <-DVE XT L688]
```

- **Rival 3, the row update: in block 0 alone of any size.** The convolution waits for it in 5 places with 6.4 us in all: two sample steps, which had it before, 1.40 in block 0 of both layers, and 0.22 in block 7 of layer 3. In the step shown above the update ends 10.2 us behind the out projections' start (VectorE's L688 at 389.22, 1.22 long, less 380.28) and the convolution's turn is at 10.5 (390.78 - 380.28), both as forecast.
- **Block 8 of layer 1: the step that failed.** The prediction said that the transfer lands 0.6 later there, as XE does. By its own figures XE ends at 11.46 behind za, where it ended at 9.72 (379.68 + 1.22 - 371.18 in [rows 2, 3]): 1.74 later, and 1.77 is what the first issue shows as a mean over the cores. Another 1.7 came from the four weight chunks, for which it had no term: an earlier silu of the layer norm was counted as a gain for `y_d` alone, without asking what stands behind it on ScalarE, and on GpSimd behind that. And the convolution took 5.0 us as a mean over the cores, not 3.7. Forecast -3.3, measured +0.7, and -3.6 once the chunks were moved back. For this one place rival 4 was the case.
- **Block 5: mis-sized.** Of 5.3 us 2.6 came. The new wait for `y_d` is 2.10 us in layer 1 and 2.27 in layer 3, against 1.7. In layer 1 the prediction also took core 6's wait and slow convolution (4.27 and 5.32) for all; as means over the cores they are 3.67 and 5.27. How the rest divides was not measured.
- **Even step: mis-sized.** Of 4.6 us 2.6 came. `y_d` is waited for 2.45 us instead of about 1, and the transposes behind it wait 1.23 for their rows, for which there was no term; the out projection takes 7.07 us on this core, as said.

```profile
639.33 7.07 PE L335 MATMUL U<-RING,YB 128*128 128x512 bf16 x32 [2.45 <-DVE YB L711]
647.62 0.61 PE L349 MATMUL HT<-IDB,HB 128*128 128x128 bf16 x8 [1.23 <-DVE HB L675]
```

- **The reciprocal: mis-sized, within reach.** 1.75 us, taken as 1.5. The groups of VectorE:

```profile
L701 DVE RECIPROCAL RST<-RST 128x256 f32<-128x256 f32 x16 | 28.0, 1753 | 52.7 <-ACT RST L522 52.7
L701 DVE RECIPROCAL RST<-RST 128x128 f32<-128x128 f32 x2 | 1.9, 950 | 0.1
```

The Trainium skill (VectorE: DVE Perf Modes, First, the fixed hardware budget) says that Reciprocal divides with a repeat count of 8, from which the prediction had worked out 2.1 us as an estimate; the measured 1.75 lies between that and the 1.5 of the sum, and decides.

- **The sample steps: mis-sized**, -1.1 predicted, -2.3 measured, of which -1.8 in layer 3.
- **The end: right**, +3.3 predicted, +3.2 measured as a mean over the cores.
- **The sum.** The terms that failed or were mis-sized are block 8 (+4.0), block 5 (+2.7), the even step (+2.0) and block 0 of layer 3 (+0.9), against some 4.6 us that samples, ordinary steps, block 3 and the even layers, mostly, gave beyond the forecast. That the second sum made up for half of the first is luck: nothing in the prediction speaks for it. This makes -17.5 as a mean over the cores and -14.9 at the slowest, whose further spread the prediction had no term for. The ratio's 10.8 is smaller still, as each profiled execution lies at another distance from its median.

## What to carry to other kernels

When a step is done sooner, look at all that stands behind it in its queue and in the next one's: here 1 MB weight loads went out 4.7 us behind a small transfer's first issue instead of 9.4 and made it later, and moving their issue behind other work took the ratio from 0.9914 to 0.9837. A function from another activation table costs little where its load can run in idle time; where the load is placed behind the wait of the instruction that needs it, a one-column call of the same function ahead of the wait takes it off the path (here 1.6%). Two edits that each give nothing may give something together, when one closes a gap that the other opens (here the wait for the transfer, which the new norm opens and the convolution's move covers); and an order that is changed on one engine must be followed on those that hand its results over (1.0124 without it, 0.9917 with it).

## What the runs showed of the hardware

- A table load takes 1.28 us, and its activation follows 0.01 behind it in the ordinary step quoted; a load right behind another activation starts 0.02 behind its end.
- The reciprocal takes 1753 ns for 128 x 256 in float32 and 950 for 128 x 128: 803 ns for 128 more columns, or 6.3 ns a column, where an addition of 256 columns takes 425 in all [rows 10].
- Sixteen transfers of 72 KB land 2.1 us after their issue in the median, and 6.5 us when four loads of 1 MB each are issued from 4.7 us behind the first of them on. The last part, for which the convolution waits, lands 12.4, 16.1 and 17.8 us behind the first issue with the loads from 13.3, 9.4 and 4.7 us on (means over the cores): a median of 2.1 does not say that the last part is in time.
- Behind a wait of 3.91 us the convolution takes 5.34 us, at a granted clock of 0.68, so partly at 1.2 GHz, and 3.71 at 1.00 behind one of 0.20: a wait on TensorE can cost more than its own length, as [rows 5, 6] had shown. The length of the wait alone does not decide it. In the kernel before, in block 8 of layer 1, cores 0 and 7 both wait 2.33 us, and the convolution takes 3.71 us on one and 5.36 on the other.
